# Down projection of each expert summed in one PSUM tile, its combine split into four 32-row tiles, half of the combine moved into the next expert

### Which function is being tuned?

```python
def hierarchical_moe(h, w_grp, b_grp, w_exp, b_exp, w_gate_up, w_down):
    ...                     # the router gives combine[token, expert], two experts per token
    gu = jnp.einsum('nd,edf->nef', xt, w_gate_up[sl])      # 2048 -> 2 x 512
    gate, up = jnp.split(gu, 2, axis=-1)
    act = jax.nn.silu(gate) * up * combine[:, sl, None].astype(gu.dtype)
    y = y + jnp.einsum('nef,efd->nd', act, w_down[sl])     # 512 -> 2048
...
x = x + hierarchical_moe(h, ...)
```

### What does the change do?

The four matmuls of one part f now go to the four column blocks c, each in its own 32-column tile, and the parts f = 0 to 3 are summed in PSUM over four rounds. So the four groups of 32 partitions hold four column blocks rather than four parts; one copy moves the 128x512 result to yt. Each combine matmul then has 32 rows of contraction, and the four of one token tile use four row tiles of the array and four PSUM banks. The combine of token tile 0 stands at the end of the item, that of token tile 1 behind slot 0 of the next item, and VectorE's adds move with them. `down_done` counts once an item, after all 16 matmuls and ahead of any combine. The output goes out as token tile 0 whole, then token tile 1 in four column blocks.

```diff
@@ -195,7 +195,7 @@
     ltb = at("ltb", [P, T], WR_AT + 3 * K)
     MC = WR_AT + 4 * K
     xg = at("xg", [P, 512], MC)
-    yt = at("yt", [P, 2, 512], MC + 2 * K)
+    yt = at("yt", [P, 512], MC + 2 * K)
     xt = at("xt", [P, 4, P], MC + 6 * K)
     gu = at("gu", [P, 256], MC + 8 * K)
     sgm = at("sgm", [P, 2, 64], MC + 9 * K)
@@ -1402,6 +1402,7 @@
     oe = rb("oe", [P, 3, NE])
     oe32 = rb("oe32", [32, 2, 32])
     gfp = rb("gfp", [P, KT])
+    sums = [pj[1][:, 0:512], pj[1][:, 512:1024], px[2][:], px[3][:]]
     ahead = [at("ahead0", [P, 4096], HR_AT), at("ahead1", [P, 4096], rb_off[0])]
     h2t = rb("h2t", [P, KT, T])
     wro = rb("wro", [P, KT, NROUTE])
@@ -1506,7 +1507,7 @@
                 elif s_ < 4:
                     sp.wait_ge(S(f"used{s_}"), n)
                 else:
-                    sp.wait_ge(S("down_done"), n * 4)
+                    sp.wait_ge(S("down_done"), n)
                 expert_slot(e, s_)
         expert(2, 2, (0, 1))
         expert(1, 1, (2, 3, 4, 5))
@@ -1520,10 +1521,13 @@
                 eo = sp.value_load(NOV[0:1, bass.ds(n + 1, 1)], min_val=0, max_val=NE - 1)
                 expert(eo, n + NE)
         ov = out[0].rearrange("(a p) d -> p a d", p=P)
+
+        sp.wait_ge(S("summed"), (nov + NE) * 8)
+        sp.dma_start(ov[:, 0, :], x_sb[:, 0, :]).then_inc(S("out_done"), 16)
         for c in range(4):
-            sp.wait_ge(S("summed"), (nov + NE) * 8 + (2 * c - 4))
-            sp.dma_start(ov[:, :, c * 512:(c + 1) * 512], x_sb[:, :, c * 512:(c + 1) * 512]).then_inc(S("out_done"), 16)
-        sp.wait_ge(S("out_done"), 64)
+            sp.wait_ge(S("summed"), (nov + NE) * 8 + c + 1)
+            sp.dma_start(ov[:, 1, c * 512:(c + 1) * 512], x_sb[:, 1, c * 512:(c + 1) * 512]).then_inc(S("out_done"), 16)
+        sp.wait_ge(S("out_done"), 80)
         sp.wait_ge(S("gates_out0"), 16 * 6)
         sp.wait_ge(S("gates_out1"), 16 * 6)
 
@@ -1571,9 +1575,8 @@
             chosen_rows(n + 1)
             act.wait_ge(S("gt_turned"), n + 1)
             act.activation(sgm[:], px[1][:, 256:512].rearrange("p (h c) -> p h c", h=2)[:, :, 0:64], ACT.Sigmoid).then_inc(S("sig_done"), 1)
-            for c in range(4):
-                act.wait_ge(S("down_done"), n * 4 + (c + 1))
-                act.activation(yt[:, c % 2, :], pj[1][:, c % 2 * 512:(c % 2 + 1) * 512], ACT.Copy).then_inc(S("y_ready"), 1)
+            act.wait_ge(S("down_done"), n + 1)
+            act.activation(yt[:], pj[0][:, 0:512], ACT.Copy).then_inc(S("y_ready"), 1)
 
         item_loop(act, item_act)
 
@@ -1619,6 +1622,8 @@
         def choose_rows(n):
 
             pe.wait_ge(S("n2_x"), 2)
+            if type(n) is not int or n > 1:
+                pe.wait_ge(S("y_ready"), n - 1)
             pe.wait_ge(S("oh_ready"), n + 1)
             for tt in range(TT):
                 for c in range(4):
@@ -1633,12 +1638,12 @@
                 mm = pe.transpose(px[0][:, j * P:(j + 1) * P], xg[:, j * P:(j + 1) * P], C("ident"))
             mm.then_inc(S("x_turned"), 1)
 
-        def combine(n, c):
-
-            pe.wait_ge(S("y_ready"), n * 4 + (c + 1))
-            for tt in range(TT):
-                pe.wait_ge(S("summed"), n * 8 + (2 * c + tt + 1))
-                pe.matmul(px[2 + tt][:], ohwt[:, tt * P:(tt + 1) * P], yt[:, c % 2, :], start=True, stop=True).then_inc(S("combined"), 1)
+        def combine(n, tt):
+
+            for c in range(4):
+                pe.wait_ge(S("summed"), n * 8 + (4 * tt + c + 1))
+                mm = pe.matmul(sums[c], ohwt[c * 32:(c + 1) * 32, tt * P:(tt + 1) * P], yt[c * 32:(c + 1) * 32, :], start=True, stop=True)
+            mm.then_inc(S("combined"), 1)
 
         def item_pe(n, peeled=None):
             pe.wait_ge(S("xt_ready"), n + 1)
@@ -1660,6 +1665,9 @@
                                        start=s_ == 0 and j == 0, stop=s_ == 3 and j == 3)
                 if not (peeled == 1 and s_ < 2):
                     mm.then_inc(S(f"used{s_}"), 1)
+
+                if s_ == 0 and peeled != 0:
+                    combine(n - 1, 1)
             choose_rows(n + 1)
             pe.wait_ge(S("gu_ready"), n + 1)
             for h in range(2):
@@ -1671,24 +1679,23 @@
             mm.then_inc(S("w_turned"), 1)
             turn_rows(n + 1)
             pe.wait_ge(S("act_ready"), n + 1)
-
+            for f in range(4):
+                g, h = f // 2, f % 2
+                if h == 0:
+                    pe.wait_ge(S(f"expert{4 + g}"), (n + 1) * 16)
+                for c in range(4):
+                    mm = pe.matmul(pj[0][c * 32:(c + 1) * 32, 0:512], act_t[:, h, g * 32:(g + 1) * 32],
+                                   RING[:, 4 + g, h * 2048 + c * 512:h * 2048 + (c + 1) * 512], start=f == 0, stop=f == 3)
+            mm.then_inc(S("down_done"), 1)
             pe.wait_ge(S("ohwt_ready"), n + 1)
-            for c in range(4):
-                for f in range(4):
-                    g, h = f // 2, f % 2
-                    if c == 0 and h == 0:
-                        pe.wait_ge(S(f"expert{4 + g}"), (n + 1) * 16)
-                    mm = pe.matmul(pj[1][f * 32:(f + 1) * 32, c % 2 * 512:(c % 2 + 1) * 512], act_t[:, h, g * 32:(g + 1) * 32],
-                                   RING[:, 4 + g, h * 2048 + c * 512:h * 2048 + (c + 1) * 512], start=True, stop=True)
-                mm.then_inc(S("down_done"), 1)
-                if c:
-                    combine(n, c - 1)
-            combine(n, 3)
+            pe.wait_ge(S("y_ready"), n + 1)
+            combine(n, 0)
         choose_rows(0)
         turn_rows(0)
         item_pe(0, 0)
         item_pe(1, 1)
-        item_loop(pe, item_pe, 2)
+        nov = item_loop(pe, item_pe, 2)
+        combine(nov + (NE - 1), 1)
 
     @block.vector
     def _(dve):
@@ -1800,10 +1807,16 @@
         link(dve.tensor_copy(NOV[0:1, 0:1], oe[0:1, 0, NE - 1:NE]))
         link(dve.tensor_copy(NOV[0:1, 1:1 + OVER], oe32[0:1, 1, 0:OVER]))
         dve.memset(oe32[:, 0, :], 0.0).then_inc(S("overflow_known"), 1)
-        dve.memset(up[:], 0.0).then_inc(S("summed"), 2)
+        dve.memset(up[:], 0.0).then_inc(S("summed"), 4)
         turned_rows(0)
 
-        def item_dve(n):
+        def add_rows(n, tt):
+            dve.wait_ge(S("combined"), n * 2 + (tt + 1))
+            for c in range(4):
+                xs = x_sb[:, tt, c * 512:(c + 1) * 512]
+                dve.tensor_tensor(xs, xs, sums[c], ALU.add).then_inc(S("summed"), 1)
+
+        def item_dve(n, first=False):
             dve.wait_ge(S("x_turned"), n + 1)
             mark_rows(n + 1)
 
@@ -1811,6 +1824,8 @@
             dve.wait_ge(S("wc_ready"), n + 1)
             for tt in range(TT):
                 dve.tensor_scalar(ohw[:, tt, :], C("slot4"), wc[:, 0, tt:tt + 1], wc[:, 1, tt:tt + 1], ALU.is_equal, ALU.mult).then_inc(S("w_ready"), 1)
+            if not first:
+                add_rows(n - 1, 1)
             dve.wait_ge(S("used3"), n + 1)
             dve.tensor_copy(gu[:].rearrange("p (h q) -> p h q", h=2), px[1][:, 0:256].rearrange("p (q h) -> p h q", h=2)).then_inc(S("gu_ready"), 1)
             dve.wait_ge(S("sig_done"), n + 1)
@@ -1822,12 +1837,10 @@
             dve.wait_ge(S("w_turned"), n + 1)
             dve.tensor_copy(ohwt[:], pj[0][:, 512:512 + T]).then_inc(S("ohwt_ready"), 1)
             turned_rows(n + 1)
-            for c in range(4):
-                for tt in range(TT):
-                    dve.wait_ge(S("combined"), n * 8 + (2 * c + tt + 1))
-                    xs = x_sb[:, tt, c * 512:(c + 1) * 512]
-                    dve.tensor_tensor(xs, xs, px[2 + tt][:], ALU.add).then_inc(S("summed"), 1)
-        item_loop(dve, item_dve)
+            add_rows(n, 0)
+        item_dve(0, True)
+        nov = item_loop(dve, item_dve, 1)
+        add_rows(nov + (NE - 1), 1)
 
     block.__exit__(None, None, None)
 
```

### What does the profiler show before the change?

How to read it: one execution, slowest core, us unless ns; L and a number is a source line. 1 busy time by engine, 2 the same in 40 slices (tenths; PEclk the granted TensorE clock), 3 DMA queues, 4 the chain that set the end, 5 groups by cost and what they waited for, 6 DMA issues and landing times.

```text
span 1761.0 us, 27301 instructions
## 1 busy us (share of the span) xinstructions
PE 1565.1 (89%) x10756; PEld 945.8 (54%) x10756; DVE 614.2 (35%) x1093; ACT 576.3 (33%) x945; POOL 617.9 (35%) x482
## 2 busy tenths in 40 slices
PE   6999999989999988995988888988898889798887
PEld 6998888878877777882333233333233323233322
DVE  2461334346657525014323232322232323232323
ACT  5453454453454455443221212121212121212121
POOL 4796886677887878880000000000000000000000
PEclk9999999999999999997999898999898989998989
DMA  7853555444545488854999999999999999999996
GB/s 271 234 210 122 185 173 181 147 153 145 179 160 176 118 263 321 276 210 152 399 429 428 429 428 428 429 429 428 429 428 429 428 429 428 428 428 429 428 428 267
DMA packets 110871, 549.59 MB, mean 312 GB/s; under 512 B 19620, under 2 KB 21976, under 8 KB 85592
## 3 DMA queue, kind: packets, MB, share of 16 engines
q1 hardware_dynamic: 110552, 548.69, 78.7%
q10 hardware_dynamic: 256, 0.03, 0.0%
HBM read 540.28 MB, written 8.39 MB: 312 GB/s over the span
## 4 chain that ended last, share of the span: by engine, by line
PE 53%; DMA 34%; DVE 6%; ACT 2%; issue 2%; POOL 2%; SPq 1%; DVEq 0%; ACTq 0%
DMA ring<-in_w_down 31%; PE pj L462 21%; PE pj L1681 10%; PE px L1641 8%; PE pj L469 6%; POOL wr L426 2%; DMA gsb<-gates_d 2%; PE px L1164 1%; PE px L1658 1%; SPq L1452 1%; PE px L958 1%; DVE st L1178 1%; PE px L888 1%; DMA ring<-in_w_in 1%; DVE rr L706 1%
## 5 line engine op out<-in xcount | busy, mean ns | idle before, releaser
L426 POOL TENSOR_TENSOR wr<-ring,wr 128x512 fp32r<-128x512 f32 (+1 forms) x472 | 614.1, 1327 | 173.7 <-ACT wr L421 167.8
L462 PE MATMUL pj<-wr,hr 128*128 128x512 f32 x1920 | 456.1, 395 | 9.4 <-ACT wr L421 6.8
L462 PEld LDWEIGHTS pj<-wr,hr 128*128 128x128 f32 x1920 | 358.5, 189 | 88.0 <-ACT wr L421 7.3
L421 ACT ACTIVATE wr<-ring 128x512 fp32r<-128x512 f32 (+1 forms) x480 | 285.1, 616 | 246.4 <-PE pj L462 167.2
L1681 PE MATMUL pj<-ring,act_t 128*32 128x512 f32 x1024 | 208.3, 750 | 105.7 <-DVE ohwt L1823 47.1
L1829 DVE TENSOR_TENSOR x_sb<-x_sb,px 128x512 f32<-128x512 f32 x256 | 176.0, 688 | 335.8 <-PE px L1641 335.8
L1641 PE MATMUL px<-yt,ohwt 128*128 128x512 f32 x512 | 264.4, 645 | 0.0
L1658 PE MATMUL px<-ring,xt 128*32 128x256 f32 x4032 | 241.0, 391 | 16.4 <-DMA ring<-in_w_gate_up 15.5
L1658 PEld LDWEIGHTS px<-ring,xt 128*32 128x32 f32 x4032 | 130.2, 108 | 134.4 <-DMA ring<-in_w_gate_up 27.7
L1641 PEld LDWEIGHTS px<-yt,ohwt 128*128 128x128 f32 x512 | 90.4, 202 | 195.5 <-issue 103.2
L1576 ACT ACTIVATE yt<-pj 128x512 f32<-128x512 f32 x128 | 76.4, 597 | 361.5 <-PE pj L1681 361.5
(11 more groups left out here) (325 smaller groups left out, 881.8 us busy)
## 6 DMA issues: line engine op xcount, KB each, us to landing
ring<-in_w_gate_up SPq DMA_DIRECT2D x126, 2048.0 KB, 22.0
ring<-in_w_down SPq DMA_DIRECT2D x64, 2048.0 KB, 15.2
ring<-in_w_in SPq DMA_DIRECT2D x44, 2048.0 KB, 8.1
ring<-in_w_out SPq DMA_DIRECT2D x8, 2048.0 KB, 10.0
ring<-in_w_branch SPq DMA_DIRECT2D x8, 1024.0 KB, 6.2
gsb<-gates_d SPq DMA_DIRECT2D x12, 512.0 KB, 6.8
ring<-in_w_branch SPq DMA_DIRECT2D x8, 512.0 KB, 6.8
ahead<-in_w_gate_up SPq DMA_DIRECT2D x2, 2048.0 KB, 7.6
```

The lines of the kernel that those rows point to most:

```text
L421: act.activation(half(hi), src, ACT.Copy).then_inc(S("split_hi"), 1)
L426: e.tensor_tensor(half(lo), src, half(hi).bitcast(F32), ALU.subtract).then_inc(S(done), 1)
L462: mm = pe.matmul(bank[:, tt * 512:(tt + 1) * 512], a_(ah, tt), wu[wh], start=first and n == 0, stop=last and n == 2)
```

### How long did it take before?

| | |
|---|---|
| time, median of 3 runs | 1761.16 us (1760.99 to 1764.04) |
| profiled execution | 1762.93 us, span 1761.0 us |
| TensorE busy | 1565.1 us (89%), mean granted clock 0.943 |
| VectorE, ScalarE busy | 614.2 us (35%), 576.3 us (33%) |
| read from HBM | 540.28 MB, written 8.39 MB |
| copy of a down block to yt (ScalarE) | 597 ns each, x128 |
| add to x_sb (VectorE) | 688 ns each, x256 |
| combine matmul, 128x128 by 128x512 | 645 ns each by the record, x512 |
| wait for the last output transfer | 3.2 us |

### What was predicted before the run?

The prediction took the item loop to be bound by its weight transfers, not TensorE: 1761.2 - 3.0 (loop's start) - 2.2 (behind the last landing) - 0.3 (last output transfer) gives about 1755.8 us, range 1752.8 to 1759.3.

### Did it help?

The kernel needs nearly the same time, 0.44% less.

The changed kernel takes 1754.57 us (median of 7 runs, 1752.99 to 1757.68) against 1761.16 us (median of 7 runs, 1759.87 to 1764.68): a ratio of 0.9956, 95% interval 0.9942 to 0.9969. The ratio says 0.44% faster; the two medians lie 6.6 us (0.37%) apart. The profiled execution took 1757.68 us, with a span of 1755.9 us.

A forecast was written before the change was run, and what follows sets the result against it.

The forecast's parts named there:

- The item loop is bound by the weight transfers: Item loop from 950 us on: transfers at 429 GB/s take the item's whole time, so TensorE savings there are worth nothing.
- the stream of weights no longer breaks off at the loop's start: Loop's start, 850 to 950 us: the gap at 870 to 880 us closes, minus 3.0 us.
- 4 us from the order: Loop's start: sixteen down matmuls without combines take about 3.9 us, so the down slots' release moves 4 us forward.
- some 4 from item 1 starting earlier: Loop's start: item 1 begins some 4 us earlier, besides the earlier release.
- The work behind the last landing: End, last landing to last add's end: 15.0 us before, 12.8 after, minus 2.2 us.
- Two rounds of down matmuls: Behind the last landing: two rounds of down matmuls at the low clock, 3.6 us.
- The copy with its hand-offs: Behind the last down matmuls: the copy and its hand-offs, 0.9 us.
- The first combine in four row tiles: Behind the last copy: four row tiles side by side, about 1.5 us at the low clock.
- The rival that had been priced: End: row tiles run one after another, 4.3 us more, early gap stays; about 1763 us, chance of slower 0.04.
- The last combine: End, between the two groups of adds: last combine of the second token tile, 1.0 us.
- Two groups of four adds: End: four adds after each token tile's combine, 2.9 us per group.
- The output: After the last add: last output transfer half as large, perhaps 0.3 us gained.

### Why was the prediction right, and which of its terms were off?

The prediction held that the loop runs at the rate of its transfers, so that the change pays only where they stand still: 3.0 us at the loop's start and 2.5 us at the end, 1755.8 us in all. Measured were 1754.57 us. The gain has two parts of about one size: 3.0 us because the stream of weights no longer breaks off at the loop's start, and 3.3 us behind the last landing.

**The item loop is bound by the weight transfers (right).** The prediction gave no value to what TensorE saves inside the loop. TensorE fell from 1565.1 to 1386.6 us busy, and the loop went on at 428 to 429 GB/s. With three extra groups of 8 matmuls in each of items 2 to 31, 118 us of busy TensorE in all, the kernel took 1754.37 us, the same as the changed kernel's 1754.57, and the weights moved at 429 GB/s. That gives back two thirds of the relief; the last third was not tried.

**The largest single cause of the gain: the stream of weights no longer breaks off at the loop's start (right, minus 3.0 forecast, minus 3.01 measured).** Before, SyncE could reload the two down slots only after matmuls with the combines of three column blocks between them, at 876.40 us, when few transfers were left in the queue: 870 to 880 us moved 305 GB/s. Now all down matmuls come first, the release is at 870.75 us, and the same stretch moves 426 GB/s. Counted from the loop's first weight issue the release moved from 42.5 to 35.6 us. That is 6.9 us, where the steps of the prediction (4 us from the order, some 4 from item 1 starting earlier) give 8: item 1's down matmuls began 4.2 us earlier, but their second half waited 1.2 us for its weights. The stretch from the first weight issue to the first matmul after the last landing fell from 908.01 to 905.00 us. With only the release of those slots held back until the item's adds were done (at 44.8 us, later than before the change), the stream broke off twice (267 GB/s in 850 to 855 us, 285 in 870 to 880), the way to the copy of the last down result grew by 5.1 us, and the kernel took 1760.83 us, 0.9992 of the kernel before (0.998 to 1.0003). That it lands level with the kernel before is chance: it loses 5.1 us where that one lost 3.0, and keeps the gain at the end. The release can matter only in the first items: later it runs well ahead of the queue, so that even the late release kept 428 GB/s.

**The work behind the last landing (right in its total, minus 2.2 forecast and minus 2.24 measured, by terms that were off and cancelled).**

- Two rounds of down matmuls were put at 3.6 us, at the half clock that the last item showed before. They took 1.92 us at full clock: this term was 1.7 us too long. Why the clock differs was not isolated.
- The copy with its hand-offs was right (0.9 forecast, 0.83 measured). The first combine in four row tiles came out at its 1.5 us by luck: that was meant for the half clock, and it was measured at full clock (1.00 granted in 1742.9 to 1744.5 us); at half clock the four row tiles of the last combine took 2.5 us. The rival that had been priced, row tiles that run one after the other at 1.45 us each (5.8 us in all), did not come true. In the loop, at full clock, the four took from 849.67 to 850.81 us, 1.1 us, while four 128-row matmuls before took 3.95. By the Trainium skill, "TensorE: Matmul & The Clock Gate", section Measured speedup vs the span model, four row tiles gain 3.07 times; here it is 3.5 times, waits for the adds included.
- The last combine was put at 1.0 us behind the adds of token tile 0. This is the step that failed, as 1.0 us leaves no room for a late start or for the half clock: it began 0.93 us after the last of these adds and ran 2.5 us at half clock, 3.4 us in all. The term was 2.4 us too short.
- Two groups of four adds were put at 2.9 us each and took 2.5 each, 0.8 us less together.

The terms that were too long (1.7 and 0.8 us) and the one that was too short (2.4 us) cancel to 0.1 us. The close total is luck, not a sign that the steps were known.

**The output (mis-sized).** The prediction gave 0.3 us for a last transfer of half the size; the stretch from the last add to the end fell by 1.1 us, from 4.06 to 2.96. It also missed what the order of the output does: with the old order put back into the changed kernel, that stretch is 5.6 us, the kernel takes 1757.46 us, and the 2.2 us saved on the compute would have left 0.7 us of gain at the end (2.24 minus the rise from 4.06 to 5.6). Before, the blocks came out of a slower chain, 2.9, 2.9 and 1.9 us apart, and their transfers could run between them; adds 0.6 us apart no longer hide 2 MB. Sending 1 MB ahead keeps most of the gain at the end.

**The put-off of the second token tile (given no gain; right).** With both combines and all adds in the same item the kernel took 1754.5 us. The compute behind the last copy of a down result got 2.2 us shorter and the output transfers 1.7 us longer, and the way to that copy grew by 0.9 us. TensorE was slower in that last item: its matmuls on the last gate and up slot took 3.03 us instead of 2.02, at a lowered clock.

The traces give -3.0 at the loop's start, -2.2 behind the last landing and -1.1 in the output, and the median is 1754.57 us.

### What carries over to other kernels?

Where a loop runs at the full rate of its weight transfers, look for the stretches in which the transfers stand still, at its start and after the last landing; here TensorE was busy 178 us less, two thirds of that given back cost nothing, and a release 6.9 us earlier in one item brought 3 us. Count a buffer free when its last reader is through, and put that reader ahead of work that doesn't read it. When the last compute gets faster, look at the order of the output again: large parts that are ready first should leave while the rest is computed.

### What did the runs show of the hardware?

- **Code behind a loop starts late.** The last combine stands behind TensorE's loop and its test for overflow items. Its first operand was ready when the first add ended at 1745.2 us, and it began at 1747.94, 2.7 us later; with the same combine inside the loop's body that gap was 0.04 us (1743.16 to 1743.20 us there). The transfers of the changed kernel in the first part of that gap, 1744.6 to 1747 us:

```profile
DMA packets 1, 0.02 MB, mean 7 GB/s; under 512 B 0, under 2 KB 0, under 8 KB 0
...
q8 instruction: 1, 0.02, 2.3%
```

  The `q8 instruction` queue carries instructions. In the kernel with that combine inside the loop's body, 1742.4 to 1744.9 us had no packet at all. So the gap holds a fetch of instructions. That fits the Trainium skill, "Runtime: NRT & Kernel Launch", section Instruction fetch mechanics: a taken branch out of the loaded pages must fetch its target first. Whose instructions that packet carried, and how much of the 2.7 us it took, was not tried apart.
- **Half clock in single items.** Stretches of the granted clock, before (1741.90 on) and changed (1740.10 and 1747.90 on):

```profile
1741.90:1745.60 3.70, 3.65 (x13) 0.66 (x13) 0.00 (x0) 0.60 (x1) 0.00 (x0) 0.50 0.00 0
```

```profile
1740.10:1742.20 2.10, 1.92 (x16) 0.42 (x16) 0.00 (x0) 0.02 (x1) 0.00 (x0) 1.00 0.00 0
1747.90:1750.50 2.60, 2.48 (x8) 0.91 (x8) 0.04 (x1) 0.00 (x0) 0.00 (x0) 0.50 0.94 384
```

  0.50 is 1.2 GHz and 1.00 is 2.4 GHz. Before, TensorE had run one group of 1.05 us between idle times of 1.96 and 1.64 us ahead of the last landing; with the new order, half of all down matmuls stand ahead of it (1.92 us, between idle times of 1.58 and 1.13), and the clock stayed full. The last combine, after 3.46 us of idle time, ran at half. These rows show what TensorE did ahead of each level; no run isolated what decides it.
- **The mean clock did not follow the amount of work.** Busy TensorE time and mean granted clock from 950 to 1700 us, in this order: before, changed, with the extra matmuls in the waits for slots, and with both combines in one item:

```profile
950.00:1700.00 750.00, 646.27 (x5108) 239.26 (x5106) 212.77 (x437) 149.42 (x205) 0.00 (x0) 0.91 1.01 428
```

```profile
950.00:1700.00 750.00, 496.88 (x5112) 194.43 (x5112) 198.71 (x437) 101.88 (x126) 0.00 (x0) 0.91 1.01 428
```

```profile
950.00:1700.00 750.00, 600.90 (x6367) 221.78 (x6364) 195.65 (x430) 101.09 (x126) 0.00 (x0) 0.97 1.01 429
```

```profile
950.00:1700.00 750.00, 572.05 (x5116) 231.95 (x5120) 197.88 (x437) 100.93 (x125) 0.00 (x0) 0.86 1.01 429
```

  The clock was 0.91 with 646 us of busy time and with 497, 0.97 with 601 and 0.86 with 572. So the amount of work alone does not order it, and no run isolated what does. The transfers moved 428 to 429 GB/s in all four.
